# Streaming encoder step on eight cores: order of the first weight transfers, of the modulation products in a unit, and of the state's transfer

**Trace summary.** One profiled execution on the slowest core, in us unless ns is written; L12 is line 12 of the kernel. 1 busy time (PEld: TensorE's weight loads), 2 busy tenths in 40 slices (PEclk: granted clock), 3 DMA queues, 4 the chain that ended last, 5 costly groups with the idle time before them and its releaser, 6 DMA issues.

```text
span 563.2 us, 11004 instructions; the slowest of 8 cores (549.2 to 563.2 us)
## 1 busy us (share of the span) xinstructions
PE 494.0 (88%) x4693; PEld 302.4 (54%) x4693; DVE 312.3 (55%) x425; ACT 221.3 (39%) x324; POOL 68.9 (12%) x142
## 2 busy tenths in 40 slices
PE   0643999999988999799969999999989779999994
PEld 0411676666656755455554555555655446666662
DVE  0011925545678165542454246312679979999894
ACT  4740527524361120004000120011369467878771
POOL 8400000410003200131004100310011000000000
PEclk9965899999997899799989999997999888999998
DMA  7996365696871098777735696667468999999990
GB/s 217 327 317 218 118 196 175 216 218 227 261 229 54 1 289 283 255 204 228 263 111 155 181 305 175 180 179 236 139 220 260 341 343 315 307 333 328 331 302 28
DMA packets 44550, 127.63 MB, mean 227 GB/s; under 512 B 4936, under 2 KB 15761, under 8 KB 44502
## 3 DMA queue, kind: packets, MB, share of 16 engines
q1 hardware_dynamic: 40484, 121.07, 67.9%
q0 software_dynamic: 2144, 4.53, 3.0%
q10 hardware_dynamic: 1874, 1.33, 0.8%
HBM read 125.97 MB, written 0.94 MB: 225 GB/s over the span
## 4 chain that ended last, share of the span: by engine, by line
PE 58%; DVE 7%; issue 1%; ACT 1%; DVEq 0%; ACTq 0%
PE gp L671 32%; PE dp L671 8%; PE dp L848 4%; DVE w_lo L1358 3%; PE dp L857 3%; PE gp L689 2%; PE dp L907 2%; PE dp L859 2%; PE dp L894 1%; PE dp L882 1%; PE dp L828 1%; PE dp L885 1%; PE dp L871 1%; DVE x_own L1710 0%; DVE tmp L1709 0%
## 5 line engine op out<-in xcount | busy, mean ns | idle before, releaser
L1358 DVE TENSOR_TENSOR w_lo<-raw,w_hi 128x1024 fp32r<-128x1024 f32 x104 | 124.0, 1221 | 51.8 <-ACT w_hi L1103 50.7
L1103 ACT ACTIVATE w_hi<-raw 128x1024 fp32r<-128x1024 f32 x104 | 107.1, 1055 | 46.3 <-DMA raw<-in_w_in 27.5
L671 PE MATMUL gp<-raw,own_h 128*77 128x512 f32 x224 | 113.8, 632 | 3.4 <-DVE mod_sum L1471 3.4
L671 PE MATMUL gp<-hn_hi,w_hi 128*128 128x512 f32 x128 | 56.7, 443 | 2.5 <-DVE hn_lo L1385 2.5
L1522 DVE TENSOR_TENSOR mm<-mm,dp 128x256 f32<-128x256 f32 x36 | 13.7, 418 | 78.0 <-PE dp L859 78.0
L671 PE MATMUL gp<-hn_lo,w_hi 128*128 128x512 f32 x128 | 52.8, 412 | 0.0
L671 PE MATMUL gp<-hn_hi,w_lo 128*128 128x512 f32 x128 | 52.6, 411 | 0.0
L671 PEld LDWEIGHTS gp<-raw,own_h 128*77 128x77 f32 x224 | 29.9, 152 | 40.4 <-issue 34.5
L1191 ACT ACTIVATE p<-dp 128x256 f32<-128x256 f32 x20 | 7.8, 388 | 94.9 <-PE dp L848 94.9
L1410 DVE SCALAR_TENSOR_TENSOR acc<-xp,vecs,acc 128x512 f32<-128x512 f32 x48 | 37.9, 790 | 1.7
L611 POOL TENSOR_TENSOR nb<-at,lvl 128x512 f32<-128x512 f32 x20 | 26.1, 1309 | 77.6 <-DVE at L1507 47.3
(11 more groups left out here) (291 smaller groups left out, 747.4 us busy)
## 6 DMA issues: line engine op xcount, KB each, us to landing
raw<-in_w_in SPq DMA_DIRECT2D x72, 512.0 KB, 5.6
raw<-in_w_ff SPq DMA_DIRECT2D x64, 512.0 KB, 14.6
raw<-in_ada_w SPq DMA_DIRECT2D x32, 512.0 KB, 5.6
ada<-in_ada_w SPq DMA_DIRECT2D x16, 512.0 KB, 17.5
raw<-in_final_ada_w SPq DMA_DIRECT2D x16, 512.0 KB, 5.8
raw<-in_w_a_out SPq DMA_DIRECT2D x8, 512.0 KB, 6.6
raw<-in_w_b_out SPq DMA_DIRECT2D x8, 512.0 KB, 4.7
raw<-in_w_o SPq DMA_DIRECT2D x8, 512.0 KB, 8.5
```

Of the source, the lines that this page charges most:

```text
L671: last = T_.matmul(out, lhs, rhs, start=start and n == 0, stop=stop and n == len(pairs) - 1)
L1103: AC(hi_at[part_place[f]], raw_at[raw_place[i]], ACT.Copy).then_inc(S["hi_done"], 1)
L1358: TT(lo_at[p], raw_at[raw_place[SPLIT[f]]], hi_at[p].bitcast(F32), ALU.subtract).then_inc(S["lo_done"], 1)
```

**Timings so far.**

| what | before |
|---|---|
| time, median of 3 (lowest to highest) | 561.55 us (560.62 to 561.71) |
| the profiled execution: its own time | 564.91 us |
| its span, slowest core (fastest core) | 563.2 us (549.2 us) |
| TensorE busy | 494.0 us, 88% |
| VectorE busy | 312.3 us, 55% |
| ScalarE busy | 221.3 us, 39% |
| mean granted TensorE clock of that core | 0.931 |
| DMA over the span | 227 GB/s |

**Reference program.**

```python
mod = (c_act @ ada_w[l] + ada_b[l])[:, None, :]            # c_act = silu(c)
sh1, sc1, gt1, sh2, sc2, gt2 = jnp.split(mod, N_ADA, axis=-1)
hn = rmsnorm(x, norm1_g[l]) * (1 + sc1) + sh1              # first needs scale sc1, then shift sh1
proj = hn @ w_in                                           # q, k, v, z, gates ...
qkv, qkv_new = causal_dwconv(jnp.concatenate([q, k, v], axis=-1), qkv_past, conv_qkv_w)
...
o, s_new = gated_delta_rule(q, k, v, g, beta, s0)          # s0: the state, first needed here
...
x = x + gt1 * y
hn = rmsnorm(x, norm2_g[l]) * (1 + sc2) + sh2
x = x + gt2 * (jnp.square(jax.nn.relu(hn @ w_ff1[l])) @ w_ff2[l])
```

**Modification.** The second weight piece of unit 4 is now issued ahead of the shift's eight pieces, where only the first was. The other pieces of the stream wait until 13 of the 16 first modulation products are done (`2 * KT - 3`). In a unit the four modulation products follow the eight weight steps, where one followed each second step, and the counter `w_used` then rises in the order of the stream. The state s0 is issued by ScalarE behind the first splits, where it was issued behind the turned tokens.

```diff
--- before.py
+++ after.py
@@ -314,12 +314,6 @@
 
         return pos(pr // 4, 2 * (pr % 4) + half)
 
-    use_order = []
-    for pr in range(4, 12):
-        at = pos_of_unit(pr, 0)
-        use_order += [at + j for j in ((2, 0, 3, 4, 1, 5) if pr in KV_UNITS else (0, 1))]
-    use_order += range(len(use_order), N_PIECES)
-
     def is_qkv(i):
 
         return stream[i][0] == WEIGHT and stream[i][1] in (B_K, B_V)
@@ -371,7 +365,7 @@
 
     def used(eng, i):
 
-        eng.wait_ge(S["w_used"], use_order.index(i) + 1)
+        eng.wait_ge(S["w_used"], i + 1)
 
     def block_ready(eng, b):
 
@@ -492,10 +486,13 @@
 
         for m in range(KT):
             first_ada(m)
-        load(0)
+        for i in range(2):
+            load(i)
         for m in range(KT, 2 * KT):
             first_ada(m)
-        for i in range(1, N_PIECES):
+
+        sp.wait_ge(S["ada_used"], 2 * KT - 3)
+        for i in range(2, N_PIECES):
             load(i)
 
         sp.wait_ge(S["mods_spilled"], 64)
@@ -750,14 +747,14 @@
         def qkv_unit(pr):
             for k in range(KT):
                 qkv_step(pr, k)
-                if k % 2:
-                    early_ada(ADA_PER_UNIT * (pr - KV_UNITS[0]) + k // 2)
                 if k == 3 and 6 <= pr <= 9:
 
                     square_sums(2 * pr - 4)
                     square_sums(2 * pr - 3)
                 if k == 3 and pr == KV_UNITS[-1]:
                     token_rows()
+            for n in range(ADA_PER_UNIT):
+                early_ada(ADA_PER_UNIT * (pr - KV_UNITS[0]) + n)
             if pr == KV_UNITS[-1]:
                 T_.matmul(B1[:, 0:2], ident[:, :], ident[:, 0:2], start=True, stop=True).then_inc(S["ada_part"], 1)
 
@@ -1085,7 +1082,6 @@
         for f in range(KT):
             act.wait_ge(S["xt_ready"], f + 1)
             AC(xT[:, f, :], gp[:, f % 4, :], ACT.Copy).then_inc(S["xt_done"], 1)
-        act.dma_start(st[:, :, :], A["s0"].rearrange("h k v -> k h v")).then_inc(S["s_in"], 16)
         act.wait_ge(S["cols_done"], 1)
         act.wait_ge(S["xt_done"], KT)
         for f in range(KT):
@@ -1111,6 +1107,8 @@
                 split(1)
         for f in range(2, PARTS):
             split(f)
+
+        act.dma_start(st[:, :, :], A["s0"].rearrange("h k v -> k h v")).then_inc(S["s_in"], 16)
 
         def gates(part):
             if part == 0:
```

**Outcome.** New time over old: 1.0172, so slower.

The changed kernel takes 571.89 us (median) where the kernel before takes 561.63 us beside it: ratio 1.0172, 95% interval 1.0113 to 1.0230, so it is slower by 1.7%, some 10 us. The profiled execution took 570.87 us.

The account below looks back on a forecast made before the run. The prediction took the first 54 us as waiting for DMA and the seven key and value units as bound by TensorE. It summed -6.5 - 5.5 + 7 = -5 us to 556.5 us, range 549 to 563.

Parts of the forecast that it names:

- The shift lands 6.5 us sooner: Before the first key and value unit: about 2.0 MB less DMA traffic, 7 us at 281 GB/s, counted as 6.5 us.
- A burst saves 0.8 us a unit, 5.5 us in all: In the seven key and value units: four modulation products back to back save TensorE about 0.8 us per unit, 5.5 us.
- The weights come 3 us later, one stall of 3.5 us and 3.5 us of smaller ones: In the units: weights queued behind more pieces come 3 us later, charged as one 3.5 us stall plus 3.5 us smaller ones.
- the 7 us of the sum: In the units: the total charge for stalls on late weights, set against the two gains of 6.5 and 5.5 us.
- The strongest way to slower: In nearly each unit: late weights hold ACT and VectorE, half clock returns, 2.5 us on seven units, 566 us; slower 0.18.
- TensorE's lead or lag carries through to the end: Behind the units: TensorE stays the limit afterwards, so the sum of -5 us counts for the whole kernel.

**Why the prediction was wrong, point by point.**

**The main cause.** The keys and values of all tokens are made in units of eight weight steps and four modulation products, QKV4 to QKV10 being the first to the seventh. The kernel became slower (571.89 against 561.63 us) because the four modulation products of a unit stand at its end. They free four of the six places of the weight ring together and late; the transfers are issued strictly in order, so the two weight pieces of the unit after next land behind four modulation pieces. ScalarE could split the first of them 10 to 11 us after the unit's end, where it was 5.5 to 5.8 us in three of four units measured before, and TensorE waited for the split, up to 5.6 us in the third unit. With the same burst behind the fourth of the eight weight steps the kernel took 555.65 us (ratio 0.9858); with the burst at the end and the old start, 572.43 us (1.0120); with the new start and the products spread as before, 562.58 us (0.9971).

**"The shift lands 6.5 us sooner": wrong size, 2.6 us.** The step was 2.0 MB less traffic ahead of the shift. The last shift product started 2.4 us sooner (mean of the cores, 46.7 against 49.1 us). Two things ate the rest. Until that product started, the DMA had moved 13.8 MB before and 12.2 MB in the changed kernel (means of the cores), so only 1.6 MB came out, worth 5.3 us at 303 GB/s. And a queue that runs empty did not fill the DMA engines: from 40 to 45 us the mean over the cores was 234 GB/s at 61% busy in the changed kernel, 303 GB/s and 100% before. The account is from the traces; no run varied the number of pieces held back.

**"A burst saves 0.8 us a unit, 5.5 us in all": right.** Where nothing waited, a unit took 14.0 us instead of 14.65, and the first two units gained 1.1 and 1.0 us, over seven units about 5.3 us. A burst of four pieces is 1.93 us of products; four single ones cost 0.67 us each and a slow restart each. With the burst in the middle of the unit, next to the sums of squares, a unit took 13.7 us.

**"The weights come 3 us later, one stall of 3.5 us and 3.5 us of smaller ones": this step failed, and it decided the sign.** The weights were 5.4 us later relative to the unit (11.2 against 5.8 us behind the first unit's end), for six pieces need 10 us even at 317 GB/s. Saving and stalls are tied: each microsecond that TensorE gained by the new start and the burst was a microsecond less for the same transfers, and on core 6 the first split came at 78.63 us where it had come at 79.46, although the unit's end had moved by 6.3 us. With starts and bursts taken off (-2.6 and -5.3 us), the pauses cost 5.9 + 2.6 + 5.3 = 13.8 us on the mean core, twice the 7 us of the sum.

**What the sum left out: the queue behind a late piece.** The wait in the third unit was for its second weight piece, which had been in place. In ScalarE's and VectorE's order the split of the first piece comes first, then the copies, two convolutions and the squares of an earlier unit, then 3 us of gate arithmetic, and only then the second split. With the gates moved behind that split the third unit took 16.4 us instead of 21.5, and the kernel 568.22 us (ratio 1.0079 against 1.0172, with intervals that just meet), as later units paused more. So the late piece delayed work that did not need it, and that work delayed a piece that had landed.

**And the clock.** The strongest way to slower that the prediction named was this: pauses would bring the half clock back, 2.5 us a unit on seven units more, 566 us. Its sum does not come out: 17.5 us more is 574 us on top of the forecast, and 567 us in place of the forecast's 7 us. The forecast itself had no term for the clock. After the pause of 5.36 us the granted clock was 0.53 for 3.8 us, and then full again, in the windows of core 6 of the changed kernel:

```profile
94.20:98.00 3.80, 3.76 (x9) 3.00 (x10) 3.26 (x5) 2.78 (x6) 0.00 (x0) 0.53 0.50 144
98.00:103.50 5.50, 5.50 (x49) 3.59 (x47) 3.60 (x7) 2.90 (x5) 0.00 (x0) 1.00 0.00 0
```

Products that start every 0.23 us at the full clock started every 0.43 us there; nine of them lost 1.8 us. That is the level of 1.2 GHz instead of 2.4 GHz. The Trainium skill, in TensorE: Matmul & The Clock Gate, Part 1, says that the throttled clock is the default and activity releases it; the trace agrees, since TensorE had stood still before the clock fell and had worked without a break before it rose. The pause of 5.4 us thus cost 7.2 us. Shorter pauses went both ways. With the gates moved, 1.78 us was followed by a clock of 0.50 for 3.3 us on one core, and 2.15 us by the full clock on another; with the old start and the burst at the unit's end, a pause of 3.50 us left the full clock. What decides between them is not shown, so a short pause can cost its own length or some 1.6 us more, half of the 3.3 us.

**The state fetched later.** It did no harm and is not the cause: the new start, which contains it, was at 0.9971. The issues of DMA, in us to landing, of the kernel before and then of the changed one:

```profile
st<-in_s ACTq DMA_DIRECT2D x1, 512.0 KB, 24.7
```

```profile
st<-in_s ACTq DMA_DIRECT2D x1, 512.0 KB, 4.1
```

The same 512 KB, issued by ScalarE, took 24.7 us among the stream of SyncE and 4.1 us when that stream was quiet. The Trainium skill, in DMA: Bandwidth & Descriptors, under Issuing engines are not separate DMA queues, says that transfers of different engines run on the same 16 DMA engines and interleave; these two numbers agree.

**Afterwards.** That TensorE's lead or lag carries through to the end was right: from the first product of the recurrence to the end it took 391.9 us before and 391.1 us after.

**What to carry to other kernels.**

When buffers of a ring are freed in a burst, ask where in the period the burst ends and what lies in the in-order queue behind the buffers that it frees: a burst that saves time on the engine can cost more by the transfers that start late. Compute, per period, the time from the freeing to the use of the piece that is fetched last (here six pieces, 10 us) and compare it with the slack that remains after the saving, for each gain upstream shortens that slack too. The same batch placed half a period earlier kept the saving and, with the new start, made the kernel 1.4% faster.

**What the runs showed of the hardware that I had not expected.**

As the queue ran empty at the end of the first stage, the mean over the cores was 234 GB/s from 40 to 45 us where the full queue of the kernel before gave 303 GB/s, and 194 GB/s against 318 GB/s from 45 to 50 us, although the held back pieces were being issued by then. The last piece of the shift decides, and its end is slow. On core 0 of the changed kernel the 16 DMA engines were 10% busy on average in the last microseconds ahead of the last shift product, which DMA released at 47.49 us:

```profile
44.00:47.00 3.00, 2.31 (x20) 0.59 (x16) 0.00 (x0) 0.00 (x0) 0.00 (x0) 0.50 0.10 41
```

That is as much as one or two engines of the sixteen at work; that it was so few of them, lagging behind the others, is my reading and not shown. Holding transfers back so that others land sooner returned 2.6 us for 1.6 MB, where the bytes alone were worth 5.3 us.
